# Order and queues of the small softmax-denominator DMAs in an eight-core attention layer

### What is the reference?

```python
def _neighbourhood_attention(q, k, v, rpb):     # 8 heads of 64, 32 x 64 grid of tokens
    def one_row(r):
        ...
        bias = rpb[:, row_rel[:, None, None, None], col_rel[None]]
        s = jnp.einsum("bnqhd,binkhd->bhnqik", qr, kr) * scale + bias[None]
        s = jnp.where(col_ok[None, None, :, :, None, :], s, NEG_INF)
        p = jax.nn.softmax(s.reshape(B, H, ncb, NA_COL_BLOCK, kh * NA_COL_SPAN), axis=-1)
        return jnp.einsum("bhnqik,binkhd->bnqhd", p.reshape(s.shape), vr)
```

### What does the change do?

Three things in branch b. SyncE now does gather h, store h and spread h of one head in a row before it turns to head h+1. Tables 3 to 7 of sequences 2 and 3 are issued by ScalarE instead, table h behind its exponential 6 of head h-2. The load of the other branch's w_v (`wv[1]`, row name `w_v_a`) moves from behind the product of head 2 to behind the product of head 6 on GpSimd.

```diff
+    def act_table(act, s, h):
+
+        act.wait_ge(s_pv, group_index(s, 0, (h - 2) * NG[0]))
+        act.dma_start(out=tabs[h % 3][:], in_=tab_d.ap()[h]).then_inc(s_tab[h % 3], 16)
+
     def act_mixer(act, s, mixer):
...
             if n in extra:
                 act_rden(act, s, *extra[n])
+            if mixer == 0 and s and n % NG[0] == 6 and 1 <= n // NG[0] <= 5:
+                act_table(act, s, n // NG[0] + 2)
...
         pool_att(pool, s, h)
         if h == 0:
             pool_wqk_a(pool, 1)
-        if h == 2:
+        if h == 6:
             pool.dma_start(out=wv[1][:], in_=wqkv_d.ap()[1][:, 0:4096]).then_inc(s_wv[1], 16)
...
         for h in range(8):
             sp_den_gather(sp, s, h)
-            if s and h + 3 < 8:
-                sp_table(sp, s, h + 3)
-            if h:
-                sp_den_spread(sp, s, h - 1)
             sp_den_store(sp, s, h)
+            sp_den_spread(sp, s, h)
+
             if s == 0 and 1 <= h and h + 2 < 8:
                 sp_table_store(sp, h + 2)
-        sp_den_spread(sp, s, 7)
```

### What did one profiled run look like?

The page is one execution under the profiler, slowest core; times in us unless marked ns, Lnnn a source line. Parts: engine busy times, 40 slices in busy tenths (PEclk is TensorE's granted clock), DMA queues, the critical chain, the costliest instruction groups (busy, mean ns, idle before and its releaser), DMA issues.

```text
span 3296.9 us, 52756 instructions; the slowest of 8 cores (3281.0 to 3296.9 us)
## 1 busy us (share of the span) xinstructions
PE 3101.4 (94%) x18692; PEld 1605.0 (49%) x18692; DVE 1806.6 (55%) x2431; ACT 1447.9 (44%) x1946; POOL 713.9 (22%) x454
## 2 busy tenths in 40 slices
PE   2878899989999999999998999999998999899999
PEld 1444584444444445467444444444547644444444
DVE  3422345667776643245567777564233457777732
ACT  3443473344444325467334444332636533444421
POOL 0223220013332011322002333101223101233300
PEclk9989999999999999999999999999999999999999
DMA  7884655442424783346444241576524634342142
GB/s 171 174 163 108 137 106 133 92 116 38 90 39 90 210 216 98 84 111 120 118 93 100 45 84 33 136 215 176 119 75 109 153 71 106 68 77 52 26 128 103
DMA packets 234638, 361.14 MB, mean 110 GB/s; under 512 B 163968, under 2 KB 176784, under 8 KB 227344
## 3 DMA queue, kind: packets, MB, share of 16 engines
q1 hardware_dynamic: 213072, 240.59, 26.7%
q0 software_dynamic: 20736, 116.04, 20.2%
q10 hardware_dynamic: 576, 1.12, 0.1%
HBM read 373.71 MB, written 76.75 MB: 137 GB/s over the span
## 4 chain that ended last, share of the span: by engine, by line
PE 72%; DMA 13%; DVE 5%; ACT 4%; issue 3%; POOL 1%; SPq 0%; DVEq 0%; ACTq 0%; POOLq 0%
PE ps L740 26%; PE ps L584 10%; PE ps L710 10%; PE ps L703 5%; DMA x_next<-x 5%; PE ps L688 4%; PE ps L776 4%; PE ps L611 3%; PE ps L641 3%; PE ps L613 3%; PE ps L572 3%; DMA stat<-sums 1%; DVE ps L1069 1%; DMA w_ada<-w_ada 1%; ACT squares L822 1%
## 5 line engine op out<-in xcount | busy, mean ns | idle before, releaser
L740 PE MATMUL ps<-hT,w_up 128*128 128x512 bf16 x4224 | 918.1, 380 | 12.3 <-DVE t_val L1260 8.1
L740 PEld LDWEIGHTS ps<-hT,w_up 128*128 128x128 bf16 x4224 | 413.2, 98 | 511.7 <-issue 19.0
L867 ACT ACTIVATE exp<-ps 128x1024 bf16<-128x1024 f32 (+7 forms) x432 | 381.7, 890 | 184.3 <-PE ps L613 163.5
L1260 DVE SCALAR_TENSOR_TENSOR t_val<-ps,spt,t_val 128x384 f32<-128x384 f32 (+3 forms) x528 | 359.9, 744 | 175.1 <-ACT t_val L967 168.2
L1313 POOL TENSOR_TENSOR gT<-t_gate,t_val 128x1024 bf16<-128x1024 f32 x132 | 308.5, 2353 | 435.1 <-DVE t_gate L1260 402.0
L776 PE MATMUL ps<-w_down,gT 128*128 128x512 bf16 x1824 | 394.3, 379 | 5.6 <-DMA w_down<-w_down 4.6
L1260 DVE SCALAR_TENSOR_TENSOR t_gate<-ps,spt,t_gate 128x384 f32<-128x384 f32 (+3 forms) x528 | 359.7, 744 | 26.6 <-ACT t_gate L967 19.7
L710 PE MATMUL ps<-hT,w_gate 128*128 128x512 bf16 x1536 | 346.2, 379 | 0.0
L584 PE MATMUL ps<-hT,w_qk 128*128 128x512 bf16 x1536 | 332.5, 379 | 1.8 <-DMA w_qk<-w_qkv 1.8
L776 PEld LDWEIGHTS ps<-w_down,gT 128*128 128x128 bf16 x1824 | 178.2, 98 | 221.7 <-issue 7.4
L967 ACT ACTIVATE t_gate<-ps,spt 128x1024 f32<-128x1024 f32 x132 | 158.8, 1207 | 216.9 <-POOL gT L1313 175.4
(11 more groups left out here) (186 smaller groups left out, 3610.0 us busy)
## 6 DMA issues: line engine op xcount, KB each, us to landing
w_up<-w_up POOLq DMA_DIRECT2D x66, 512.0 KB, 5.9
x_merge<-x SPq DMA_DIRECT2D x48, 512.0 KB, 5.3
x<-x_merge SPq DMA_DIRECT2D x48, 512.0 KB, 2.7
x<-x SPq DMA_DIRECT2D x48, 512.0 KB, 3.7
y<-x SPq DMA_DIRECT2D x48, 512.0 KB, 4.4
x_next<-x SPq DMA_DIRECT2D x32, 512.0 KB, 5.1
rden<-rden_rows SPq DMA_DIRECT2D x24, 512.0 KB, 6.8
w_gate<-w_gate POOLq DMA_DIRECT2D x24, 512.0 KB, 9.9
```

Source lines behind the costliest of these rows:

```text
L740: i = pe.matmul(bank(4 * half + tcn), lhsT=wup[u % 3][:, half * 1024 + k * 128:half * 1024 + k * 128 + 128], rhs=hT[:, k * S + tcn * 512:k ...
L867: act.activation(out=tap(expb[p % NEXP], 1024, 0, [(512, 2), (1, cols)]), in_=bankap(b, 0, [(512, 2), (1, cols)]), func=AF.Exp, scale=0.12 ...
L1260: return dve.scalar_tensor_tensor(out=t[:, lo:hi], in0=bank(b, src, hi - lo), scalar=w, in1=t[:, lo:hi], op0=ALU.mult, op1=ALU.add)
```

### What were the times without the change?

| | |
|---|---|
| median of 3 runs | 3305.89 us (3303.05 to 3306.18) |
| the profiled execution | 3298.46 us, span of its slowest core 3296.9 us |
| spans of the 8 cores | 3281.0 to 3296.9 us, mean granted clock 0.989 to 0.990 |
| TensorE busy | 3101.4 us (94%) |
| VectorE, ScalarE, GpSimd busy | 55%, 44%, 22% |
| gather `stat<-sums`, 8 KB, 24 times | median 2.9 us to landing |
| store `rden_rows<-stat`, 8 KB, 24 times | median 4.0 us |
| spread `rden<-rden_rows`, 512 KB, 24 times | median 6.8 us |
| `table<-tab` on SyncE's queue, 760.5 KB, 16 times | median 7.6 us |
| `table<-G` on GpSimd's queue, 760.5 KB, 8 times | median 17.8 us |
| `w_v_a<-w_qkv` on GpSimd's queue, 1024 KB, 3 times | median 8.8 us |

### What was expected?

It took TensorE, busy 94% of the span, as the bound, with only its waits to win. From 3305.9 us it subtracted 3 and 1 for about 3302 us, range 3290 to 3315.

### Did it help?

Run time stayed within half a per cent, up by 0.45%.

The changed kernel took 3316.82 us in the median (lowest 3308.81), the kernel before 3302.61 us on the same chips: ratio 1.0045, 95% interval 1.0026 to 1.0064. It is slower by about 14 us (9 to 21 by the interval). Runs in which the cores of one die showed a markedly lower clock are left out of every ratio here.

A forecast was written before the change was run, and what follows sets the result against it.

The forecast's parts named there:

- a round: Branch b, sequences 2 and 3: gather 2.9, store 4.0, issues and reciprocal 1.5, about 8.4 us, close to a head's 9.4.
- the feared wait for it: Sequences 2 and 3: the gather of head h+1 must wait until the store of head h lands, 4.0 us in the median.
- the 2 to 4 us back: Expected gain in sequences 2 and 3 together, out of some 7 us of TensorE's waits for VectorE's copies.
- the one slow gather of sequence 2, 7.14 us: Kernel before: a gather against a median of 2.9 us, put down to a 760.5 KB table and a spread ahead.
- strongest way to the other side: Sequence 1: serial gather, store, spread holds copies and late tables; TensorE's waits grow about 10 us, time about 3316 us.
- a last table that lands 5 to 8 us sooner: Sequence 1: without the 1 MB w_v ahead on its queue, the last table lands perhaps 5 to 8 us sooner after issue.
- tables 6 and 7 to be issued 3 to 10 us later: Sequence 1: store and gather no longer overlap, so products of heads 1 and 2, then these issues, come 3 to 10 us later.
- winning 0 to 3: Sequence 1: net gain of 0 to 3 us, from the sooner last table against later products and table issues.

### Why was the prediction wrong?

**The outcome.** The prediction was 3302 us, a gain of about 4 us on the 3305.9 us known then, with 3290 to 3315 as its range; measured were 3316.8 us against 3302.6, 0.45% slower. The main cause is the new order of SyncE's DMAs. With the old order alone put back and the rest of the change kept, the kernel took 3291.6 us, ratio 0.9977 against 1.0045, and the heads of branch b 237.4 us in place of 256.4. With gather, store and spread of one head in a row, the gather of the next head goes out right behind the 512 KB spread, in the first sequence behind a 760.5 KB table store too, and the third gather now meets a fresh 1 MB load of w_qk on GpSimd's queue.

**Which step failed.** The prediction saw that the gather would stand behind the spread, and priced a round by the medians of before: 2.9 us for the gather, 4.0 for the store, 1.5 for issues, 8.4 us in all, below a head's 9.4. That left nothing to spare, as heads 2 to 5 of sequence 2 take only 8.2 to 8.4 us, and both medians moved. The store, with nothing ahead of it any more, landed in 1.7 and 1.9 us in the mean of sequences 2 and 3, so the feared wait for it was small. The gather rose from 3.4 us to 4.5 and 4.9 in the mean, and the third one from 2.1 us to 10.6 and 9.8. In place of the 2 to 4 us back, sequences 2 and 3 lost 2.6 and 3.6 us.

The missing term is the load of w_qk. The prediction had its trace in hand: it took the one slow gather of sequence 2, 7.14 us, to be slow for the table and the spread ahead of it on its own queue. That table had just landed and the spread had 2.5 us to go, but w_qk had gone out 3.1 us before on GpSimd's queue (kernel before, start, us, what):

```profile
1307.19 0.59 POOL L1383 DMA_DIRECT2D w_qk<-w_qkv  x1
1310.31 0.48 SPq L1589 DMA_DIRECT2D stat<-sums  x1
```

The load landed at 1317.25 us and the gather at 1317.45. This load follows the product of head 1, which the new order makes earlier: 28.7 us from the start of the heads of sequence 2 instead of 35.2, with the third gather at 29.8 in both. The prediction asked of products only when they are ready and didn't ask what they release.

**Why a late gather costs at once.** VectorE inverts head h's row before it copies head h+1. The third gather of sequence 2 left VectorE idle for 11.0 us ahead of its reciprocal on the slowest core, TensorE waited 4.6 us for the copies, and the granted clock then had a mean of 0.76 for 10 us. In the mean of the cores the fifth head took 15.0 us where it took 8.4 before; heads 6 to 8 got 4 us of it back. The prediction had this link in its strongest way to the other side, with 3316 us and little weight. That this number is near the measured 3316.8 is in part chance: it put the whole growth, 10 us, into the first sequence, and that one grew by 5.1 us and the two others by 6.2.

**Sequence 1.** The prediction expected a last table that lands 5 to 8 us sooner after its issue once w_v is gone from ahead of it: right, 16.9 us became 10.6, and 9.9 with w_v moved alone. It expected tables 6 and 7 to be issued 3 to 10 us later: in the mean it was 3.4 and 2.1 us, at the lower end and below. What it put at nothing in its sum were the copies: TensorE's waits for them rose from 6.0 to 22.3 us while those for tables fell from 12.8 to 1.3, and the sequence went from 100.2 to 105.3 us instead of winning 0 to 3.

**What of it is w_v, order and tables.** Moving w_v alone, on the kernel before, gave a ratio of 0.9973 (0.9958 to 0.9987), some 9 us, and 6.9 us less in the heads: more than twice what the prediction gave the whole change, hidden in it under the loss from the order. Tables on ScalarE's queue, beside the old order and the moved w_v, gave 0.9977, the same within the intervals; with the new order their part in the time isn't settled (1.0029, 0.9998 to 1.0059, with them back on SyncE). The Trainium skill, in "DMA: Bandwidth & Descriptors", section "Issuing engines are not separate DMA queues", says that transfers started by different engines run on the same 16 DMA engines and interleave, so that a second issuer saves only issue time. In the whole time this case agrees: 0.9977 against 0.9973. For a single small transfer a second issuer did more, and to the worse: with the tables on ScalarE's queue the gather beside w_qk took 8.5 and 9.4 us, against 6.1 and 7.2 with the old order, w_v moved and the tables on SyncE's queue.

**How the 19 us of the order divide.** With the spread cut to 32 KB, which leaves out most of the normalisation, and the new order kept, 15.6 us of the heads came back. With the second half of w_qk loaded behind the product of head 5 it was 13.8 us of the heads, though the load was then late for branch a and the kernel took 3335.2 us. With the table stores of the first sequence moved away from ahead of the gathers it was 7.0 us, all in that sequence. The three overlap and don't add up.

What makes the third gather late is above all that w_qk goes out ahead of it. Without that load it took 2.8 and 4.9 us, behind the spread. In the first sequence of the changed kernel the spread and the table store stood ahead of it on every core; where w_qk had gone out 1.8 to 2.8 us before (three cores) it took 16.2 to 18.6 us, where w_qk followed it by 0.6 to 1.3 us (five cores) 7.2 to 8.4. And a spread ahead isn't needed: in the run with the old order put back, six fourth gathers had none ahead of them, only w_qk before and a table on ScalarE's queue beside, and took 8.2 to 9.6 us. So the order costs in two ways, by the bulk it puts ahead of the gather on its own queue and by letting w_qk out before the third gather; how much each is of the 19 us stays open.

The Trainium skill, in "DMA: Bandwidth & Descriptors", section "Queues, rings and completion order", says that each DMA engine consumes one queue's descriptors in ring order and takes turns between queues packet by packet. The trace of the changed kernel agrees: in 4 us of the third gather's wait in sequence 2, GpSimd's queue got 73 packets through, SyncE's 69 and ScalarE's 55, with 0.60, less than 0.01 and 0.33 MB. The gather's 8 KB are 128 packets of 64 B, and the 1 MB load has 128 of 8 KB, so that both end together: in the kernel before, the fourth gathers of sequences 2 and 3 landed 0.2 to 0.4 us behind w_qk on all eight cores. An estimate from the same 4 us: a packet of w_qk held an engine for 0.66 us (75.4% of 16 engines, 73 packets) and one of the table for 0.27, so the gather's eight turns on each engine are 5.3 us beside the load alone and 7.5 beside both. Measured beside the load alone, with the spread landed, were 4.9 to 7.3 us (seven fourth gathers, in the kernel before and with w_v moved alone); the table on ScalarE's queue added 2.4 and 2.2. No run changed the number of the gather's packets, so the turns are read from traces and not tested by an edit.

### What carries over to other kernels?

On a shared DMA queue, issue the small transfer that an in-order engine waits for ahead of the large one that nobody needs yet, even if this splits a chain that looks tidy in a row; and look at the other queues as well, since a large load that one of them has just begun delays it too. Count a small transfer's packets and not only its bytes: here 8 KB in 64 B pieces lasted as long as the 1 MB beside it. Price a moved transfer by what stands ahead of it in its new place and by what the other queues carry at that moment, not by its median in the old one; and ask of every step that gets earlier which transfer it releases. And when a change has several parts, read the stage that only some of them touch: here sequence 1, which the moved tables never touched, showed both the gain of w_v and most of what the order costs.

### What was not expected of the hardware?

An 8 KB gather took from 2.1 us (third of sequence 2 before, mean of the cores) to 18.6 us (third of sequence 1 after, one core), depending on what was ahead of it and beside it. In sequence 2, in the mean of the cores, it took 2.1 us with the large transfers behind it, 2.8 behind a spread without w_qk, 6.6 about 3 us behind the issue of w_qk, and 10.6 about 1 us behind it with a spread ahead and a table on ScalarE's queue. Beside the 1 MB load it landed 0.2 to 0.4 us after the load itself, as if it were as large: its 128 packets of 64 B took turns one for one with the load's 128 of 8 KB. A wait of 4.6 us on TensorE was followed by 10 us at a mean granted clock of 0.76.
